# A projection from rounded halves in a hybrid decoder block, and the bias rows' pieces at another place

**Profile.** How to read it: one execution, slowest core, us unless ns; L and a number is a source line. 1 busy time by engine, 2 the same in 40 slices (tenths; PEclk the granted TensorE clock), 3 DMA queues, 4 the chain that set the end, 5 groups by cost and what they waited for, 6 DMA issues and landing times.

```text
span 1584.9 us, 19998 instructions
## 1 busy us (share of the span) xinstructions
PE 1510.9 (95%) x6807; PEld 1196.5 (75%) x6808; DVE 1294.1 (82%) x1185; ACT 997.0 (63%) x886; POOL 244.0 (15%) x136
## 2 busy tenths in 40 slices
PE   7999988899689999999999999999999999999994
PEld 4478875458568888888888888888888888888883
DVE  2578045553779999999999999999999999999992
ACT  3524343431467777777776777777767777777771
POOL 0024350200270101010100011100000111111100
PEclk9999999999689999999999999999999999999997
DMA  7112222111799999999999999999999999999980
GB/s 265 54 53 102 78 100 83 53 63 58 260 336 358 380 378 379 362 364 370 374 381 383 388 371 367 365 372 375 377 385 377 364 368 370 371 380 374 385 334 13
DMA packets 99684, 458.42 MB, mean 289 GB/s; under 512 B 15750, under 2 KB 18458, under 8 KB 66794
## 3 DMA queue, kind: packets, MB, share of 16 engines
q1 hardware_dynamic: 89034, 439.13, 71.1%
q0 software_dynamic: 10624, 18.95, 5.0%
HBM read 452.34 MB, written 23.51 MB: 300 GB/s over the span
## 4 chain that ended last, share of the span: by engine, by line
PE 69%; DVE 1%; DMA 1%; issue 1%; ACT 0%; SPq 0%; POOL 0%; ACTq 0%; POOLq 0%
PE bank L1575 22%; PE bank L1577 22%; PE bank L1576 22%; PE bank L1556 3%; DMA ring<-in_w_exp 1%; PE bank L1563 1%; DVE wl L1444 1%; PE bank L1549 0%; ACT x_sb_r L1362 0%; DVE pick L1433 0%; DVE xl L1450 0%; DVE rows_sb_r L1444 0%; ACT y L1377 0%; ACT wh L1362 0%; POOL out_y L1238 0%
## 5 line engine op out<-in xcount | busy, mean ns | idle before, releaser
L1444 DVE TENSOR_TENSOR wl<-ring,wh 128x2048 fp32r<-128x2048 f32 x256 | 578.4, 2287 | 39.1 <-ACT wh L1362 38.5
L1362 ACT ACTIVATE wh<-ring 128x2048 fp32r<-128x2048 f32 x252 | 475.8, 1916 | 43.6 <-DMA ring<-in_w_exp 37.4
L1575 PE MATMUL bank<-wh,xh 128*128 128x512 f32 x752 | 297.7, 396 | 1.6 <-DVE xl L1450 1.6
L1577 PE MATMUL bank<-wh,xl 128*128 128x512 f32 x752 | 294.2, 391 | 0.0
L1576 PE MATMUL bank<-wl,xh 128*128 128x512 f32 x752 | 293.7, 391 | 0.0
L1444 DVE TENSOR_TENSOR rows_sb_r<-ring,x_sb_r 128x2048 fp32r<-128x2048 f32 x128 | 287.6, 2284 | 3.0 <-ACT x_sb_r L1362 2.6
L1362 ACT ACTIVATE x_sb_r<-ring 128x2048 fp32r<-128x2048 f32 x128 | 240.6, 1913 | 27.2 <-DMA ring<-in_w_exp 27.0
L1233 POOL DMA_INDIRECT xg<-xn_rows,slot_tab x30 | 62.5, 2084 | 765.1 <-PE bank L1556 765.1
L1575 PEld LDWEIGHTS bank<-wh,xh 128*128 128x128 f32 x752 | 141.7, 188 | 37.3 <-issue 8.9
L1577 PEld LDWEIGHTS bank<-wh,xl 128*128 128x128 f32 x752 | 141.8, 189 | 30.2
L1576 PEld LDWEIGHTS bank<-wl,xh 128*128 128x128 f32 x752 | 141.9, 189 | 28.7
(11 more groups left out here) (285 smaller groups left out, 2288.5 us busy)
## 6 DMA issues: line engine op xcount, KB each, us to landing
ring<-in_w_exp SPq DMA_DIRECT2D x384, 1024.0 KB, 9.3
ring<-in_w_in SPq DMA_DIRECT2D x6, 2048.0 KB, 8.2
x_sb<-in_x SPq DMA_DIRECT2D x8, 512.0 KB, 4.2
ring<-in_w_out SPq DMA_DIRECT2D x2, 2048.0 KB, 8.7
ring<-in_w_proj_a SPq DMA_DIRECT2D x1, 2048.0 KB, 7.5
ring<-in_w_proj_b SPq DMA_DIRECT2D x1, 2048.0 KB, 7.7
xn_rows<-rows_sb SPq DMA_DIRECT2D x4, 512.0 KB, 2.6
out_y<-x_sb SPq DMA_DIRECT2D x4, 512.0 KB, 13.1
```

The source lines that it names most:

```text
L1362: act.activation(high(w), ring[:, q, :], ACT.Copy).then_inc(wh_set, 1)
L1444: dve.tensor_tensor(low(w), ring[:, q, :], high(w).bitcast(F32), ALU.subtract).then_inc(wl_set, 1)
L1575: pe.matmul(bank, a_high, high(w)[:, cols], start=start, stop=False)
L1577: return pe.matmul(bank, a_low, high(w)[:, cols], start=False, stop=stop)
```

**Starting point.**

| what | value |
|---|---|
| median of 3 runs | 1587.1 us (1585.65 to 1588.13) |
| the profiled execution's own time | 1586.62 us |
| its span | 1584.9 us |
| PE busy | 1510.9 us (95%) |
| DVE busy | 1294.1 us (82%) |
| ACT busy | 997.0 us (63%) |
| POOL busy | 244.0 us (15%) |
| mean granted TensorE clock | 0.977 |

**Task.**

```python
y_b = dsa_mixer(q, kv, q_idx, k_idx, w_idx, w_uv)       # (1, 512, 512)
merged = g_a * (y_a @ w_proj_a) + g_b * (y_b @ w_proj_b)
x = x + merged @ w_out
x = x + moe(rms_norm(x, norm2_g), w_router, b_router, w_exp1, b_exp1, w_exp2, b_exp2)
# in moe, for each block of rows of one expert:
#   hb = xb @ w_exp1[e] + b_exp1[e] ... y = act @ w_exp2[e] + b_exp2[e]
```

**Patch.**

- `wpb` and `ybT` get high and low halves. ScalarE rounds the weights in the second and third turn of the attention loop, GpSimd subtracts; ScalarE's copy of each quarter of `ybT` is its high half, and VectorE makes the low half.
- The projection uses `three`, and each of its first four steps waits for its own quarter.
- The high weights lie in `early_w`'s twin, so the load of the bias rows, which uses `early_w`, is issued after the projection and after the loads of two expert units.
- The bias pieces are made by ScalarE ahead of the first three tiles of the output projection, and by VectorE ahead of its half tiles 0 and 2. They are stored after the third tile's rows are scaled.

```diff
+        wpb_high = early_w_high[:, :, :].rearrange("p a (b n) -> p (a b) n", b=2)
+        wpb_low = ring_low[:, 4:6, :].rearrange("p a (b n) -> p (a b) n", b=2)
+        ybT_high, ybT_low = v_sb_r, xnT_high
...
             sp.dma_start(wout[:, 4:8, :], wo_rows[:, 4:8, :]).then_inc(out_w_rest, 16)
+            sp.wait_ge(o_ready, len(HALVES))
+            sp.wait_ge(s_masked, NT * H)
+            sp.wait_ge(pT_ready, PT_BEFORE[-1])
+            for t in range(NT):
+                sp.dma_start(x_sb[:, t, :], x_rows[:, t, :]).then_inc(x_again, 16)
+
+            sp.wait_ge(pb_ready, KD)
+            for j in (4, 5):
+                sp.dma_start(ring[:, j, :], w_exp1[0, j * P:(j + 1) * P, :]).then_inc(landed[j], 16)
             for part in range(3):
                 sp.dma_start(bfull[32 * part:32 * part + 32, 0:2 * DE], b_exp1).then_inc(vecs_loaded, 16)
                 sp.dma_start(bfull[32 * part:32 * part + 32, 2 * DE:2 * DE + D], b_exp2).then_inc(vecs_loaded, 16)
-            sp.wait_ge(o_ready, len(HALVES))
-            sp.wait_ge(s_masked, NT * H)
-            sp.wait_ge(pT_ready, PT_BEFORE[-1])
-            for t in range(NT):
-                sp.dma_start(x_sb[:, t, :], x_rows[:, t, :]).then_inc(x_again, 16)
-
-            sp.wait_ge(pb_ready, KD)
-            for j in (4, 5):
-                sp.dma_start(ring[:, j, :], w_exp1[0, j * P:(j + 1) * P, :]).then_inc(landed[j], 16)
-            sp.wait_ge(bias_piece, 3)
-            for part in range(3):
-                sp.dma_start(bias_pieces[:, :, part, :],
...
             for t in range(NT - 1):
                 sp.wait_ge(r_scaled, t + 1)
+                if t == NT - 2:
+                    sp.wait_ge(bias_piece, 3)
+                    for part in range(3):
+                        sp.dma_start(bias_pieces[:, :, part, :],
...
-            for q in range(4):
-                pool.wait_ge(high_set, 15 + q)
-                if q == 2:
+            for i, (q, high) in enumerate(((0, out_high[0]), (1, out_high[1]), (4, early_w_high[:, 0, :]),
+                                           (5, early_w_high[:, 1, :]), (2, out_high[2]), (3, out_high[3]))):
+                pool.wait_ge(high_set, 15 + i)
+                if i == 2:
                     pool.wait_ge(norm_set, 4 * len(HALVES))
-                pool.tensor_tensor(ring_low[:, q, :], ring[:, q, :], out_high[q].bitcast(F32), ALU.subtract
+                pool.tensor_tensor(ring_low[:, q, :], ring[:, q, :], high.bitcast(F32), ALU.subtract
                                    ).then_inc(low_set, 1)
...
+                if i in (1, 2):
+                    act.wait_ge(pa_ready, KD)
+                    act.wait_ge(pb_loaded, 16)
+                    act.activation(early_w_high[:, i - 1, :], ring[:, 3 + i, :], ACT.Copy).then_inc(high_set, 1)
...
-                act.activation(ybT[:, j, :], banks[j][:, :], ACT.Copy).then_inc(yb_taken, 1)
+                act.activation(ybT_high[:, j, :], banks[j][:, :], ACT.Copy).then_inc(yb_taken, 1)
...
                 act.activation(merged_high[:, c, :], gaT[:, c, :], ACT.Copy).then_inc(act_high_set, 1)
-                if c in (0, 3, 6):
-                    take_piece(c // 3)
-
-            for t in range(NT):
+
+            for t in range(NT):
+                if t < 3:
+                    take_piece(t)
                 act.wait_ge(x2_taken, 2 * t + 2)
...
+            for j in range(4):
+                dve.wait_ge(yb_taken, j + 1)
+                dve.tensor_tensor(ybT_low[:, j, :], banks[j][:, :], ybT_high[:, j, :].bitcast(F32), ALU.subtract
+                                  ).then_inc(act_low_set, 1)
...
-                if c in (2, 5):
-                    leave_piece((c + 1) // 3)
             merged_lower(KD - 1)
             for j in range(2 * NT):
                 t, n = j // 2, j % 2
+                if j in (0, 2):
+                    leave_piece(j // 2 + 1)
                 dve.wait_ge(x2_ready, j + 1)
...
-            pe.wait_ge(yb_taken, 4)
+            pe.wait_ge(low_set, 18)
             for c in range(KD):
                 if c >= 4:
                     pe.wait_ge(merged, c - 3)
-                product(banks[4 + c % 4][:, :], [(wpb[:, k, c * P:(c + 1) * P], ybT[:, k, :]) for k in range(G)]
-                        ).then_inc(pb_ready, 1)
+                for k in range(G):
+                    if c == 0:
+                        pe.wait_ge(act_low_set, G + k + 1)
+                    last = three(banks[4 + c % 4][:, :], wpb_high[:, k, c * P:(c + 1) * P],
+                                 wpb_low[:, k, c * P:(c + 1) * P], ybT_high[:, k, :], ybT_low[:, k, :],
+                                 k == 0, k == G - 1)
+                last.then_inc(pb_ready, 1)
```

More of the change, by code:

```diff
@@ L396, in _ @@
             sp.dma_start(wout[:, 4:8, :], wo_rows[:, 4:8, :]).then_inc(out_w_rest, 16)
-            for part in range(3):
-                sp.dma_start(bfull[32 * part:32 * part + 32, 0:2 * DE], b_exp1).then_inc(vecs_loaded, 16)
-                sp.dma_start(bfull[32 * part:32 * part + 32, 2 * DE:2 * DE + D], b_exp2).then_inc(vecs_loaded, 16)
             sp.wait_ge(o_ready, len(HALVES))
@@ L408, in _ @@
                 sp.dma_start(ring[:, j, :], w_exp1[0, j * P:(j + 1) * P, :]).then_inc(landed[j], 16)
-            sp.wait_ge(bias_piece, 3)
             for part in range(3):
-                sp.dma_start(bias_pieces[:, :, part, :],
-                             bias[32 * part:32 * part + 32, 0:2 * DE].rearrange("e (j n) -> e j n", j=4)
-                             ).then_inc(bias_stored, 16)
+                sp.dma_start(bfull[32 * part:32 * part + 32, 0:2 * DE], b_exp1).then_inc(vecs_loaded, 16)
+                sp.dma_start(bfull[32 * part:32 * part + 32, 2 * DE:2 * DE + D], b_exp2).then_inc(vecs_loaded, 16)
             rows = xn2_rows.rearrange("(t p) d -> p t d", p=P)
@@ L416, in _ @@
                 sp.wait_ge(r_scaled, t + 1)
+                if t == NT - 2:
+                    sp.wait_ge(bias_piece, 3)
+                    for part in range(3):
+                        sp.dma_start(bias_pieces[:, :, part, :],
+                                     bias[32 * part:32 * part + 32, 0:2 * DE].rearrange("e (j n) -> e j n", j=4)
+                                     ).then_inc(bias_stored, 16)
                 sp.dma_start(rows[:, t, :], rows_sb[:, t, :]).then_inc(rows_stored, 16)
@@ L1051, in _ @@
                     if j == 0:
-                        pe.wait_ge(low_set, 15 + q)
-                        pe.wait_ge(act_low_set, G + k + 1)
+                        pe.wait_ge(low_set, 15 + q if q < 2 else 17 + q)
+                        pe.wait_ge(act_low_set, 2 * G + k + 1)
                     last = three(banks[j % 4][:, :], merged_high[:, k, t * P:(t + 1) * P],
```

**After the run.** New time over old: 1.0021, so close to no change.

The changed kernel took 1590.08 us (median, 1588.65 to 1591.61), the kernel before 1586.7 us beside it (1585.57 to 1588.13). The ratio is 1.0021, with a 95% interval of 1.0012 to 1.0029: about 3.4 us slower, or 0.21%.

What follows compares the result with a forecast made beforehand. TensorE was taken to set the pace through the second mixer's projection and the output projection: -6.4 us in the projection, +6.8 us of waiting, +1.5 us of clock, about +2 us, so 1589.0 us, range 1584.5 to 1592.5 us.

Steps and rivals of the forecast that it cites:

- the band of 0.2%: Whole kernel: time within 0.2% of the kernel before, chance 0.60, against 0.14 for faster and 0.26 for slower.
- The projection: Second mixer's projection: 32 products cost 21.9 us, not 27.7; 0.78 us wait goes; output projection starts about 6.4 us earlier.
- the sum: Whole kernel: -6.4 us in the projection, +6.8 us of waiting, +1.5 us of clock, about +2 us.
- The load: Bias rows behind projection and two expert loads: 3.3 MB at 313 GB/s, landing 10.5 us and little latency later, near 347.5.
- The forecast rate, 313 GB/s: Load of expert units and bias rows: 3.3 MB moves at the rate of an earlier stretch that moved as much.
- The wait: TensorE, done with its third output tile about 353, waits for scaled rows until about 359.2: +6.8 us in total.
- The clock: TensorE around its 6 us idle time: granted clock 0.83, costing up to 1.7 us, 1.5 us in the total.
- the way out: Bias rows' load: landing earlier than forecast would lead to a faster end; chance of faster 0.14.

**Why the prediction was right.**

The kernel took 1590.1 us where 1589.0 was forecast and 1584.5 to 1592.5 was given, so the time held. It came out 0.21% above the kernel before, just beyond the band of 0.2% to which most of the chance (0.60) was given. The prediction was that TensorE saves 6.4 us in the projection, waits 6.8 us for the first tile's scaled rows because the bias rows' load now comes late, and loses 1.5 us to its clock. Things went in that order. The load's latency was mis-sized, the clock's cost came about in another way, and 0.7 us that came back at the end hid part of the two misses.

**The main cause of the outcome.** The change put the load of the bias rows behind the projection, and the first step of the bias pieces ahead of the first output addition in VectorE's order. So TensorE waited 8.32 us for the first scaled rows. With the load left as late and only the pieces made one tile later, that wait was gone and the kernel took 1579.4 us, against 1590.1 with the change and 1586.7 before: 10.7 us hung on where those steps stand. ScalarE's and VectorE's steps were moved together in that run; in the changed kernel it was VectorE's subtraction that ended last ahead of the additions. With the bias steps moved alone and the projection left in float32, the kernel took 1596.6 us.

**The projection: right.** It was to cost 21.9 us in place of 27.7, with the 0.78 us wait ahead of it gone. That makes 6.6 us, of which the sum took 6.4. From ScalarE's first copy ahead of the projection to the second matmul of the output projection it took 342.96 - 309.29 = 33.67 us before and 337.64 - 310.66 = 26.98 us after, 6.7 less. Whole kernels say the same: 1596.6 us with the float32 projection and the moved bias steps, 1590.1 with both changed. The saving is that one float32 product costs two matmul records of 0.43 us, 0.87 us together, and three products of rounded values 0.68 us. The Trainium skill, FP8 and Floating Point Precision, section TensorE Precision Notes, has true float32 as four passes through the array; the trace agrees, with 0.87 / 0.228 = 3.8 times one rounded product.

**The load: the term that was mis-sized, by its latency.** The step "it lands some 10.5 us and a little latency later, near 347.5" gave 10.5 us to the transfer and 0.5 us to latency, 11.0 us from the end of the projection to ScalarE's first piece. It took 350.55 - 337.41 = 13.1 us. The transfer took what was forecast, 10.5 us at 310 GB/s (338.85 to 349.35). The latency took 2.6 us: 1.4 us from the end of the projection to the first data, and 1.2 us from the last data to ScalarE's start.

The forecast rate, 313 GB/s, was sound because the stretch that it was read from, 250 to 260 in the kernel before, held nearly the same loads: half of `w_out` (2.1 MB) and then the very same bias rows. Two rates lie in its mean, as in the changed kernel (windows of the kernel before: length, busy of PE, PEld, DVE, ACT, POOL, granted clock, DMA share, GB/s):

```profile
251.00:255.00 4.00, 0.66 (x4) 0.42 (x4) 2.56 (x15) 1.80 (x8) 0.00 (x0) 1.00 1.02 415
257.00:260.00 3.00, 3.00 (x12) 2.32 (x10) 2.23 (x11) 0.50 (x1) 0.00 (x0) 0.67 0.98 208
```

In the changed kernel the expert units came at 422 GB/s (340 to 344) and the bias rows at 213 (345 to 349). The Trainium skill, SBUF — State Buffer, section Door 1: The DMA port swizzle, says that bandwidth depends on how many of the 16 memory ports the partitions reach; by its table 32 neighbouring partitions, which each of the bias loads writes, reach 8. The measured 213 against 422 GB/s agrees, though no run here changed the partitions.

**The wait: right in kind, short in size.** From ScalarE's first copy ahead of the projection to the end of the first scaled rows it took 49.49 us before (358.78 - 309.29) and 51.50 after (362.16 - 310.66), 2.0 more where 0.4 at most was forecast. The miss of 1.6 us is the load's 2.1 us, less the 0.5 us by which the projection ended sooner than forecast. Before the change TensorE's transposes began 0.3 us after the rows were ready (359.12), so TensorE itself was 1.7 us late (51.56 against 49.83 us). As idle time of TensorE that is 8.3 us, where the sum had 6.8.

**The clock: right in size, in part by luck.** Up to 1.7 us was forecast, with 1.5 in the sum. From the start of the first transposes to the addition of the fourth half tile it took 365.65 - 359.12 = 6.53 us before and 370.62 - 362.22 = 8.40 after, 1.9 more. From 362 to 366 the granted clock was 0.50, the lower of its two levels (1.2 GHz), after TensorE had been busy for 1.90 of 10 us. With 32 further matmuls, whose result nobody reads, put into the wait the clock stayed at 1.00 there, and the stretch from ScalarE's first copy to the router logits took 1.55 us less. The Trainium skill, TensorE: Matmul & The Clock Gate, section "Wait — 56ns, not 53.3ns?", gives 426.7 ns from start to start of 512 columns at the low level; in this trace it was 0.43 us there (364.41 to 364.84). At the high level the page has 215.7 ns, and the traces here show 227, so the measured figure is the one to use. The forecast had taken a mean of 0.83 over 10 us from another stretch (250 to 260), and that same stretch had 0.67 in the profile of the changed kernel. The clock behind the wait was lower and for a shorter time, and part of its low stretch lay in the wait, where it cost nothing: a mean of 0.86 over 352 to 362, at levels of 1.00 and 0.50, is 2.8 us at the low one.

**What was left out.** About 0.7 us came back at the end: counted from ScalarE's first copy, the changed kernel was 3.6 us behind at the fourth half tile (59.96 against 56.36) and 2.9 us at the logits (97.04 against 94.16). The last transposes took 1.97 us at a granted clock of 0.50 in the kernel before and 1.09 us at 1.00 in the changed one. Why the clock fell ahead of them in one execution and not in the other isn't shown. With it the region adds up: 1.7 of waiting beyond the projection's gain, 1.9 of clock and -0.7 are 2.9 us more, where 0.4 and 1.5 were forecast, with nothing to come back. And the prediction called the way out, bias rows that land earlier, but not how little it would bring alone: with the load ahead of the expert units the kernel took 1584.2 us, because a wait of 3.0 us was left and the clock fell with that one too, at a cost of 2.8 us.

**What to carry to other kernels.**

When a buffer is taken for something new, look at what its old user's load now stands behind, and then at what stands behind that load in the order of an engine: here an urgent addition stood behind a piece that nothing was waiting for. Put a step that waits for a late load behind the steps whose inputs are there; it is worth more than issuing the load earlier (1579.4 against 1584.2 us). A wait of TensorE is to be costed with the slow matmuls behind it: waits of 3 and of 8 us both had them, at 2.8 and 1.9 us. And a load that something waits for costs more than its bytes: here 2.6 us of latency stood around a transfer of 10.5 us.

**What the runs showed of the hardware.**

- A short wait cost more clock than a long one. After 3.00 us of idle time of TensorE the granted clock was 0.54 over the next 6 us, and the work behind it took 2.8 us longer; after 8.32 us it was 0.50 over 4 us, and the work took 1.9 us longer. In both the clock was at its low level for about 6.8 us, of which 2.8 us lay before the work began again after the long wait and about 1 us after the short one (0.84 over 352 to 356, at levels of 1.00 and 0.50, is 1.3 us, the last 0.3 of them beside the work). It isn't a fixed time: with the bias steps moved alone it was about 10 us (0.67 over 360 to 365, 0.50 to 370, 0.91 to 380).
- Matmuls whose result nobody reads made a kernel faster: 32 of them in an 8 us wait took it from 1590.1 to 1587.3 us.
- Loads into 32 partitions each moved 213 GB/s at a DMA busy share of 1.02, loads into all 128 moved 422 GB/s at the same share. The busy share alone doesn't show how fast a load is.
- Around the transfer of 3.3 MB (10.5 us) stood 1.4 us ahead of the first data and 1.2 us between the last data and the start of the engine that waited for them.
